# A DMA-fed encoder layer: one place per gate result, and every other weight load issued by ScalarE

## The chip, the cores and the metric

The kernel runs on the 8 cores of one Trainium2 chip. Nothing passes between the cores: each computes 64 of the 256 tokens and half of the 4096 output columns, so four groups of tokens times two halves of columns make eight cores. The metric is the device time of the slowest core, in microseconds.

## The reference

One layer of an encoder, with 256 tokens and a model width of 4096, all in float32:

- `h = rmsnorm(x)`; `q, k, v, z = h @ w_in` (4096, 1024, 1024 and 4096 columns); q and k are normalised by head; 32 query heads share 8 key heads.
- Scores within a distance of 128 tokens, less a slope times the distance, with one learned sink logit for each head; softmax; times v.
- `x1 = x + (attention * silu(z)) @ w_out`.
- The part that the change touches: `out = x1 + (p @ w_proj) * sigmoid(rmsnorm(x1) @ w_gate)`.

The core of the last line in the reference:

```python
gate = jax.nn.sigmoid((rms_norm(x, norm_g) @ w_gate).astype(jnp.float32))
return x + (p_i @ w_proj) * gate.astype(x.dtype)
```

## The kernel before

**Units.** All weights pass through the core once, as 456 units (`make_units`, L89). A unit is 128 rows of a weight: 1024 columns (512 KB) or 1536 columns (768 KB), and 512 columns (256 KB) for the last eight. Units 0 to 255 are the input projection in four phases of 64, and in them a unit "a" of 1024 columns (even numbers) alternates with a unit "b" of 1536 (odd numbers). Units 256 to 383 are `w_out`, 384 to 455 are `w_gate` with four units of `w_proj` among them. The first and second quarter of the gate's columns are made together in part 0 (from unit 384), the third in part 1 (from unit 420), the fourth in part 2 (from unit 436).

**What a unit goes through.** The sync engine (SP) loads it into a ring of 11264 columns, `raw_w` (L323). ScalarE copies it, rounded, into `w_hi` (`hi`, L417). VectorE subtracts that from the raw values and leaves the rest in `w_lo` (`lo`, L583). TensorE multiplies with both (L765 to L777 and L850 to L852). `hi(u)` waits for the unit's load and for a place in the ring of `w_hi`, which comes free when TensorE is done with a unit three or four back (`W_AFTER`). A load of unit u waits until VectorE is done with the first `RAW_AFTER[u]` units. In the input projection this is u - 7, later u - 10, and up to u - 14 among the last eight units.

**Order.** Each engine runs one list in program order over all units; attention, the sums of `x1` and the gate are put between the units by number (`phase_of`, `x1_parts_of`, `gate_part_of`). SP issues in the order of the units. For units of "a" in the first phase it first loads a tile of x (128 KB, L320) into a ring of four, and waits for three counters before it (L317 to L319).

**The gate.** The gate's columns leave in five pieces, numbers 0 to 4. For a piece, ScalarE copies the lower half of the sums out (`gate_low`, L512), VectorE adds the upper half into `gs` (`gate_sum`, L712), ScalarE applies the sigmoid in place (L520), POOL multiplies by `pj` and adds `x1` (L406, L408; VectorE for the last two, L754, L758), and SP stores it (L310). `gs` has two places and piece n uses place n % 2. Piece 2 therefore waits at L711 for the store of piece 0, and piece 4 at L575 for the stores of pieces 0 and 2. The stores of pieces 0 and 1 are issued by SP behind the load of unit 444 (`STORE_AFTER`), the others behind all loads. Piece 2's `gate_sum` stands on VectorE behind `lo(438)`, and its sigmoid on ScalarE behind `hi(440)`.

**ScalarE's own loads.** ScalarE issues eight small loads (g1 at the start, the others every second unit from unit 4 on) on a queue of its own.

Of the kernel before, what the change touches and what calls it, by code (L numbers as in the profile page):

```python
# [19 lines left out]
ALU = mybir.AluOpType  # L20
ACT = mybir.ActivationFunctionType
# [6 lines left out]
N = 512  # L28
# [9 lines left out]
OWN = SEQ * COL_HALVES // CORES  # L38
HALF = D_MODEL // COL_HALVES
KT = D_MODEL // P  # L40
# [33 lines left out]


SMALL_AT, SMALL_USED = 4, 24


@dataclass
# [39 lines left out]
UNITS, FIRST = make_units()  # L119
# [17 lines left out]
RAW_AT, RAW_AFTER = ring(RAW_COLS)  # L137
W_AT, W_AFTER = ring(W_COLS)
RAW_SEMS = max(u - after for u, after in enumerate(RAW_AFTER)) + 1
# [6 lines left out]
def encoder_layer(nc, xT, w_a, w_b, w_out, w_gate, w_proj, pT, g1T, g2T, q_gT, k_gT, sink, key_pos, own_pos, out):  # L146
    ctx = ExitStack()
    with ctx:
# [3 lines left out]
        def sem(name):  # L152
            return ctx.enter_context(nc.semaphore(name))
# [10 lines left out]
        over = sb_over("over_aT", KT * T_COLS)  # L164
# [6 lines left out]
        x1S = aT[:, :, :].rearrange("q k c -> q (k c)")[:, 0:KT * 2 * OWN].rearrange("q (k s t) -> q k s t", k=KT, s=2)  # L171
        x1, pj = over[0:OWN, 4096:8192], over[0:OWN, 8192:10240]
        low = over[0:OWN, 10240:12288].rearrange("q (b n) -> q b n", b=4)
        gs = over[0:OWN, 12288:13312].rearrange("q (b n) -> q b n", b=2)
        xg = over[:, 13312:14336].rearrange("q (c j t) -> q c j t", c=2, t=OWN)
        x1_junk = over[0:OWN, 14336:16384].rearrange("q (b n) -> q b n", b=4)

# [35 lines left out]
        ss1, ms1, r1 = p_raw[0:OWN, 0, 0:BLOCKS], p_raw[0:OWN, 1, 0:1], p_raw[0:OWN, 1, 8:9]  # L213

        ps = ctx.enter_context(nc.psum_tensor("ps", [P, 8, N], F32))


        raw_in = [sem(f"raw_in{k}") for k in range(RAW_SEMS)]
        hi_done, lo_done, unit_done = sem("hi_done"), sem("lo_done"), sem("unit_done")
# [3 lines left out]
        g1_in, vec_in, pos_in, p_in = sem("g1_in"), sem("vec_in"), sem("pos_in"), sem("p_in")  # L223
# [18 lines left out]
        pj_low, pj_ready = sem("pj_low"), sem("pj_ready")  # L242
        g_low, g_sum, g_sig, g_mul, g_out = (sem("g_low"), sem("g_sum"), sem("g_sig"), sem("g_mul"), sem("g_out"))

        stored = [sem("stored_even"), sem("stored_odd")]

        def raw(u):
            return raw_w[:, RAW_AT[u]:RAW_AT[u] + UNITS[u].cols]
# [38 lines left out]
        block = ctx.enter_context(nc.Block())  # L287


        @block.sync  # L290
        def _(sp):
            def source(unit):
                if unit.kind == "a":
                    return w_a[unit.part, unit.kt]
                if unit.kind == "b":
                    return w_b[unit.part, unit.kt]
                if unit.kind == "out":
                    return w_out[unit.part, unit.kt, unit.sub]
                if unit.kind == "proj":
                    return w_proj[unit.sub, unit.kt]  # L300
                if unit.part == 0:
                    return w_gate[unit.kt]
                block_of = w_gate[KT + (unit.part - 1) * KT // 2 + unit.kt // 2]
                return block_of[:, unit.kt % 2 * N:unit.kt % 2 * N + unit.cols]

            def store(piece):
                n = PIECE_NO[piece]
                _, lo, hi, col = piece
                sp.wait_ge(g_out, n + 1)
                sp.dma_start(out[:, col:col + hi - lo], gs[:, n % 2, 0:hi - lo]).then_inc(stored[n % 2], 16)  # L310

            for u, unit in enumerate(UNITS):
                if unit.kind == "a" and unit.part == 0:
                    kt = unit.kt
                    if kt >= X_RING:

                        sp.wait_ge(x_lo, kt - X_RING + 1)  # L317
                        sp.wait_ge(x_squared, kt - X_RING + 1)
                        sp.wait_ge(x_kept, kt - X_RING + 1)  # L319
                    sp.dma_start(x_st[:, kt % X_RING, :], xT[kt]).then_inc(x_in[kt % X_RING], 16)  # L320
                if RAW_AFTER[u] > 0:
                    sp.wait_ge(lo_done, RAW_AFTER[u])
                sp.dma_start(raw(u), source(unit)).then_inc(raw_in[u % RAW_SEMS], 16)  # L323
                if u == FIRST["gate", 1] + STORE_AFTER:
                    for piece in PIECES[0]:
                        store(piece)
            for piece in PIECES[1] + PIECES[2]:
                store(piece)
            for half in range(2):
                sp.wait_ge(stored[half], 16 * len(range(half, len(PIECE_NO), 2)))  # L330


        @block.gpsimd
        def _(pool):
# [66 lines left out]
            for piece in PIECES[0] + PIECES[1]:  # L401
                n = PIECE_NO[piece]
                _, lo, hi, col = piece
                part = gs[:, n % 2, 0:hi - lo]
                pool.wait_ge(g_sig, n + 1)
                pool.tensor_tensor(part, part, pj[:, col:col + hi - lo], ALU.mult).then_inc(g_mul, 1)  # L406
                pool.wait_ge(g_mul, n + 1)
                pool.tensor_tensor(part, part, x1[:, col:col + hi - lo], ALU.add).then_inc(g_out, 1)  # L408
# [3 lines left out]
        def _(act):  # L412
            def hi(u):
                act.wait_ge(raw_in[u % RAW_SEMS], 16 * (u // RAW_SEMS + 1))
                if W_AFTER[u] > 0:
                    act.wait_ge(unit_done, W_AFTER[u])
                nc.scalar.activation(split(w_hi, u), raw(u), ACT.Copy).then_inc(hi_done, 1)  # L417
# [95 lines left out]

            def gate_sigmoid(piece):
                n = PIECE_NO[piece]
                _, lo, hi_, _ = piece
                act.wait_ge(r1_ready, 1)
                act.wait_ge(g_sum, n + 1)
                part = gs[:, n % 2, 0:hi_ - lo]
                nc.scalar.activation(part, part, ACT.Sigmoid, scale=r1).then_inc(g_sig, 1)  # L520

            act.dma_start(g1[:, :], g1T).then_inc(g1_in, 16)
            act.wait_ge(g1_in, 16)

            def small_load(n):
                if n == 0:
# [11 lines left out]
                elif n == 6:  # L538
                    act.dma_start(p_raw[:, :, :], pT).then_inc(p_in, 16)

            for u, unit in enumerate(UNITS):
                if unit.kind == "a" and unit.part == 0:
                    token_hi(unit.kt)
                hi(u)
                if u % 2 == 0:
                    small_load(u // 2 - SMALL_AT // 2)
                if u == SMALL_USED:
                    act.wait_ge(vec_in, 64)
                    act.wait_ge(p_in, 16)
                    nc.scalar.activation(pS[:, :, 0, :], p_raw[:, :, :], ACT.Copy).then_inc(p_hi, 1)  # L550
                p, i = phase_of(u)
                if p is not None:
                    attention(p, i, u - i)
                for c, i in x1_parts_of(u):
                    x1_out(c, i)
                b = u - FIRST["proj", 0] - 6
                if 0 <= b < 4:
                    act.wait_ge(unit_done, FIRST["proj", 0] + 2 * PLE_T)
                    act.wait_ge(x1_ready, BLOCKS)
                    nc.scalar.activation(low[:, b, :], ps[BOTTOM, (6, 7, 4, 5)[b], :], ACT.Copy).then_inc(pj_low, 1)  # L560
                part, i = gate_part_of(u)
                if i == 1:
                    for k, piece in enumerate(PIECES[part]):
                        if part == 0 and k == 0:
                            act.wait_ge(pj_ready, 4)
                        gate_low(piece, u - i)
                elif i == 4:
                    for piece in PIECES[part]:
                        gate_sigmoid(piece)
            act.wait_ge(unit_done, len(UNITS))  # L570
            for piece in PIECES[2]:
                n = PIECE_NO[piece]
                bank, lo, hi_, _ = piece

                act.wait_ge(stored[n % 2], 16 * (n // 2))  # L575
                nc.scalar.activation(gs[:, n % 2, 0:hi_ - lo], ps[TOP, bank, lo:hi_], ACT.Sigmoid, scale=r1).then_inc(g_sig, 1)


        @block.vector
        def _(dve):  # L580
# [124 lines left out]

            def gate_sum(piece):
                n = PIECE_NO[piece]
                bank, lo_, hi_, _ = piece
                dve.wait_ge(g_low, n + 1)
                if n >= 2:  # L710
                    dve.wait_ge(stored[n % 2], 16 * (n // 2))  # L711
                nc.vector.tensor_tensor(gs[:, n % 2, 0:hi_ - lo_], ps[TOP, bank, lo_:hi_], low[:, n % 2, 0:hi_ - lo_], ALU.add)\  # L712
                  .then_inc(g_sum, 1)


# [31 lines left out]
            for piece in PIECES[2]:  # L747
                n = PIECE_NO[piece]
                _, lo_, hi_, col = piece
                part = gs[:, n % 2, 0:hi_ - lo_]  # L750
                if n == PIECE_NO[PIECES[2][0]]:
                    dve.wait_ge(g_out, n)
                dve.wait_ge(g_sig, n + 1)
                nc.vector.tensor_tensor(part, part, pj[:, col:col + hi_ - lo_], ALU.mult).then_inc(g_mul, 1)  # L754

                dve.wait_ge(g_out, n)
                dve.wait_ge(g_mul, n + 1)
                nc.vector.tensor_tensor(part, part, x1[:, col:col + hi_ - lo_], ALU.add).then_inc(g_out, 1)  # L758
# [247 lines left out]
```

## Time and profile before

| | before |
|---|---|
| timed runs | 863.92 and 866.93 us, median 865.43 |
| the profiled execution | 867.75 us |
| its slowest core (core 6), first to last instruction | 866.0 us |
| its cores' spans | 854.2 to 866.0 us |
| busy on core 6: PE, DVE, ACT, POOL | 722.9, 716.1, 611.2, 249.6 us |
| moved by DMA on core 6 | 276.07 MB, mean 319 GB/s |

The page gives the busy time of each engine on the slowest core, a strip of 40 equal slices with the busy share of each engine, of the 16 DMA engines and the rate that they moved, the DMA queues, the chain that ended last, and the costliest groups of instructions. PE is TensorE, DVE VectorE, ACT ScalarE and SP the sync engine; ACTq and SPq are the sides of ScalarE and of the sync engine that issue DMAs. L417 is line 417 of the kernel. An arrow `<-` names what the instruction before it waited for.

### The profile page before, as it was taken

The numbers are of one execution on the slowest core, as the hardware profiler recorded it, in microseconds if no ns is written. First come the engines' busy times: TensorE is split into PE (matmuls) and PEld (weight loads), VectorE is DVE, ScalarE is ACT, GpSimd is POOL, SyncE is SP. The second block draws the span as 40 slices with busy tenths as digits, with TensorE's granted clock in tenths as the row PEclk, the third lists the DMA queues.
The fourth block names the chain that finished last, engine by engine and source line by source line (L and its number), as shares of the span: only waits on it lengthen the run. The fifth ranks groups of instructions, "written<-read, shape, count | busy, mean of one in ns | idle before, by whom it ended". The sixth has DMA issues, their size and how long they took to land.

```text
span 866.0 us, 8535 instructions; the slowest of 8 cores (854.2 to 866.0 us)
## 1 busy us (share of the span) xinstructions
PE 722.9 (83%) x2886; PEld 502.6 (58%) x2886; DVE 716.1 (83%) x686; ACT 611.2 (71%) x693; POOL 249.6 (29%) x189
## 2 busy tenths in 40 slices
PE   4777888899999899998899998887787788777757
PEld 3555555687676667676676675455464555444424
DVE  5889999888888878878879888888878798878955
ACT  5666566687776876876776867876866686767653
POOL 2556667155031082031091131090300000020412
PEclk9999999899999999999999999999999899999988
DMA  8999999999999999999999999999999999999990
GB/s 267 321 295 330 324 330 328 335 319 339 334 335 334 331 337 330 334 339 326 339 336 328 334 336 334 329 332 325 287 315 339 318 344 318 346 315 342 318 303 27
DMA packets 71868, 276.07 MB, mean 319 GB/s; under 512 B 8784, under 2 KB 13264, under 8 KB 71824
## 3 DMA queue, kind: packets, MB, share of 16 engines
q1 hardware_dynamic: 70672, 275.28, 96.8%
q10 hardware_dynamic: 1152, 0.24, 0.2%
q8 instruction: 23, 0.38, 0.2%
q14 instruction: 21, 0.17, 0.1%
HBM read 274.97 MB, written 0.52 MB: 318 GB/s over the span
## 4 chain that ended last, share of the span: by engine, by line
DMA 63%; DVE 21%; ACT 8%; PE 6%; issue 2%; SPq 0%; ACTq 0%; DVEq 0%
DMA raw_w<-in_w_b 38%; DVE w_lo L583 17%; DMA raw_w<-in_w_out 16%; ACT w_hi L417 7%; DMA raw_w<-in_w_gate 7%; DMA out<-over_aT 2%; PE ps L765 1%; PE ps L766 1%; PE ps L850 1%; PE ps L851 1%; PE ps L852 1%; PE ps L775 1%; PE ps L776 0%; PE ps L777 0%; DVE qs L612 0%
## 5 line engine op out<-in xcount | busy, mean ns | idle before, releaser
L583 DVE TENSOR_TENSOR w_lo<-raw_w,w_hi 128x1024 fp32r<-128x1024 f32 (+1 forms) x456 | 633.1, 1411 | 125.8 <-ACT w_hi L417 123.0
L417 ACT ACTIVATE w_hi<-raw_w 128x1024 fp32r<-128x1024 f32 (+1 forms) x456 | 529.6, 1170 | 228.7 <-DMA raw_w<-in_w_b 118.2
L765 PE MATMUL ps<-w_hi,aT 128*128 128x512 f32 x608 | 254.4, 418 | 50.0 <-DVE w_lo L583 41.7
L766 PE MATMUL ps<-w_lo,aT 128*128 128x512 f32 x608 | 240.7, 396 | 0.0
L765 PEld LDWEIGHTS ps<-w_hi,aT 128*128 128x128 f32 x608 | 115.5, 190 | 123.3 <-DVE w_lo L583 94.6
L765 PE MATMUL ps<-w_hi,goS 128*128 128x512 f32 x256 | 116.2, 454 | 40.1 <-DVE w_lo L583 37.0
L775 PE MATMUL ps<-w_hi,aT 128*128 128x512 f32 x256 | 107.7, 421 | 36.3 <-DVE w_lo L583 32.0
L766 PEld LDWEIGHTS ps<-w_lo,aT 128*128 128x128 f32 x608 | 115.7, 190 | 20.4
L766 PE MATMUL ps<-w_lo,goS 128*128 128x512 f32 x256 | 105.1, 410 | 0.0
L765 PEld LDWEIGHTS ps<-w_hi,goS 128*128 128x128 f32 x256 | 50.8, 198 | 87.8 <-DVE w_lo L583 76.7
L777 PE MATMUL ps<-w_hi,aT 128*128 128x512 f32 x256 | 101.6, 397 | 0.0
L776 PE MATMUL ps<-w_lo,aT 128*128 128x512 f32 x256 | 101.5, 396 | 0.0
L775 PEld LDWEIGHTS ps<-w_hi,aT 128*128 128x128 f32 x256 | 48.6, 190 | 68.3 <-issue 43.6
L777 PEld LDWEIGHTS ps<-w_hi,aT 128*128 128x128 f32 x256 | 48.9, 191 | 11.1
L766 PEld LDWEIGHTS ps<-w_lo,goS 128*128 128x128 f32 x256 | 51.0, 199 | 7.3
L776 PEld LDWEIGHTS ps<-w_lo,aT 128*128 128x128 f32 x256 | 48.9, 191 | 7.8
L352 POOL TENSOR_TENSOR over_P<-over_P 128x256 f32<-128x256 f32 x31 | 49.4, 1594 | 2.4
L387 POOL TENSOR_TENSOR zs<-zs,qs 128x512 f32<-128x512 f32 x4 | 5.2, 1297 | 138.2 <-ACT qs L477 138.2
L364 POOL TENSOR_TENSOR rstd<-ss,mhalf 128x8 f32<-128x8 f32 x4 | 8.9, 2226 | 117.1 <-DVE ss L635 117.1
L398 POOL TENSOR_TENSOR p_raw<-p_raw,mhalf 64x1 f32<-64x1 f32 x1 | 4.9, 4896 | 116.7 <-DVE p_raw L704 116.7
L395 POOL TENSOR_TENSOR goS<-kvs,goS 128x512 fp32r<-128x512 f32 x4 | 8.8, 2202 | 84.5 <-ACT goS L484 84.5
L376 POOL TENSOR_SCALAR S<-dist,slopes 128x256 f32<-128x256 f32 x16 | 33.0, 2075 | 0.0
(123 smaller groups left out, 505.7 us busy)
## 6 DMA issues: line engine op xcount, KB each, us to landing
raw_w<-in_w_b SPq DMA_DIRECT2D x128, 768.0 KB, 12.4
raw_w<-in_w_a SPq DMA_DIRECT2D x128, 512.0 KB, 12.7
raw_w<-in_w_out SPq DMA_DIRECT2D x128, 512.0 KB, 14.9
raw_w<-in_w_gate SPq DMA_DIRECT2D x60, 512.0 KB, 14.7
S<-in_xT SPq DMA_DIRECT2D x32, 128.0 KB, 13.9
raw_w<-in_w_proj SPq DMA_DIRECT2D x4, 512.0 KB, 15.0
raw_w<-in_w_gate SPq DMA_DIRECT2D x8, 256.0 KB, 9.5
out<-over_aT SPq DMA_DIRECT2D x3, 128.0 KB, 16.0
```

The source lines that it names most:

```text
L352: pool.tensor_tensor(sq_sum, sq_sum, x_sq[:, kt % 2, :], ALU.add).then_inc(own_squares, 1)
L364: pool.tensor_tensor(rstd[:, :], ss[:, :], mhalf[:, :], ALU.pow).then_inc(rstd_ready, 1)
L376: last = pool.tensor_scalar(S[:, j, :], dist[:, :], slopes[:, p * PAIRS + j:p * PAIRS + j + 1], None, ALU.mult)
L395: pool.tensor_tensor(goS[:, p * HEADS:(p + 1) * HEADS, 1, :], go.rearrange("q (h t) -> q h t", t=OWN), goS[:, p * HEADS:(p + 1) * HEADS, 0 ...
L417: nc.scalar.activation(split(w_hi, u), raw(u), ACT.Copy).then_inc(hi_done, 1)
L583: nc.vector.tensor_tensor(split(w_lo, u), raw(u), split(w_hi, u).bitcast(F32), ALU.subtract).then_inc(lo_done, 1)
L765: nc.tensor.matmul(ps[:, bank, :], stationary, split(w_hi, u, col, N), start=first, stop=False)
L766: return nc.tensor.matmul(ps[:, bank, :], stationary, split(w_lo, u, col, N), start=False, stop=last)
L775: nc.tensor.matmul(ps[:, t, :], top, whi, start=kt == 0, stop=False)
L776: nc.tensor.matmul(ps[:, t, :], top, wlo, start=False, stop=False)
L777: nc.tensor.matmul(ps[:, t, :], rest, whi, start=False, stop=kt == KT - 1)
L850: nc.tensor.matmul(where, x1S[:, k, 0, :], whi, start=k == 0, stop=False)
```

## The change

It has three parts.

1. `gs` becomes 2048 columns wide, at an unused place of the same memory, and each piece lies at its own column. The waits for earlier stores (L575, L710 and L711) go; one counter of stores is left, which SP waits for at the end.
2. SP issues the loads of even units alone. ScalarE issues those of odd units on its own queue. The first four (units 1, 3, 5, 7) are issued at its start. Load v is issued behind `hi(RAW_AFTER[v] + 2)`, after a wait for the same counter `lo_done >= RAW_AFTER[v]` that SP would have waited for.
3. ScalarE's wait for g1 stands behind these first four loads.

```diff
-        gs = over[0:OWN, 12288:13312].rearrange("q (b n) -> q b n", b=2)
+        gs = over[0:OWN, 16384:18432]
...
-                if RAW_AFTER[u] > 0:
-                    sp.wait_ge(lo_done, RAW_AFTER[u])
-                sp.dma_start(raw(u), source(unit)).then_inc(raw_in[u % RAW_SEMS], 16)
+                if u % 2 == 0:
+                    if RAW_AFTER[u] > 0:
+                        sp.wait_ge(lo_done, RAW_AFTER[u])
+                    sp.dma_start(raw(u), source(unit)).then_inc(raw_in[u % RAW_SEMS], 16)
...
+            def odd_loads(places):
+                for v in range(1, len(UNITS), 2):
+                    if places(RAW_AFTER[v]):
+                        if RAW_AFTER[v] > 0:
+                            act.wait_ge(lo_done, RAW_AFTER[v])
+                        act.dma_start(raw(v), source(UNITS[v])).then_inc(raw_in[v % RAW_SEMS], 16)
+
+            odd_loads(lambda after: after == 0)
+            act.wait_ge(g1_in, 16)
             for u, unit in enumerate(UNITS):
                 if unit.kind == "a" and unit.part == 0:
                     token_hi(unit.kt)
                 hi(u)
+                odd_loads(lambda after: after > 0 and after == u - LOADS_BEHIND)
...
-                act.wait_ge(stored[n % 2], 16 * (n // 2))
-                nc.scalar.activation(gs[:, n % 2, 0:hi_ - lo], ps[TOP, bank, lo:hi_], ACT.Sigmoid, scale=r1).then_inc(g_sig, 1)
+                nc.scalar.activation(gs[:, col:col + hi_ - lo], ps[TOP, bank, lo:hi_], ACT.Sigmoid, scale=r1).then_inc(g_sig, 1)
...
                 dve.wait_ge(g_low, n + 1)
-                if n >= 2:
-                    dve.wait_ge(stored[n % 2], 16 * (n // 2))
-                nc.vector.tensor_tensor(gs[:, n % 2, 0:hi_ - lo_], ps[TOP, bank, lo_:hi_], low[:, n % 2, 0:hi_ - lo_], ALU.add)\
+                nc.vector.tensor_tensor(gs[:, col:col + hi_ - lo_], ps[TOP, bank, lo_:hi_], low[:, n % 2, 0:hi_ - lo_], ALU.add)\
                   .then_inc(g_sum, 1)
```

`LOADS_BEHIND` is 2.

## Rows read from the trace of the kernel before

**Rows 1.** The page, core 6: DMA strip and rate in 40 slices, main queue.

```profile
DMA  8999999999999999999999999999999999999990
GB/s 267 321 295 330 324 330 328 335 319 339 334 335 334 331 337 330 334 339 326 339 336 328 334 336 334 329 332 325 287 315 339 318 344 318 346 315 342 318 303 27
q1 hardware_dynamic: 70672, 275.28, 96.8%
```

**Rows 2.** Stretches: length, busy us by engine, granted clock, DMA share, GB/s.

```profile
200.00:240.00 40.00, 37.79 (x162) 27.74 (x161) 34.14 (x33) 28.06 (x30) 7.37 (x5) 1.00 1.00 334
600.00:640.00 40.00, 32.05 (x135) 21.78 (x134) 30.63 (x33) 31.74 (x40) 7.33 (x5) 0.96 1.00 294
720.00:760.00 40.00, 30.90 (x112) 18.14 (x112) 33.48 (x34) 30.41 (x34) 0.01 (x1) 1.00 1.00 334
```

**Rows 3.** Who waited for whom: us in total, times, longest us.

```profile
ACT w_hi L417 <- DMA raw_w<-in_w_b: 118.2, 110, 2.9
...
DVE over_aT L712 <- DMA out<-over_aT: 8.4, 1, 8.4
...
SPq L323 <- DVE w_lo L583: 642.9, 436, 6.9
```

**Rows 4.** VectorE's, ScalarE's and SP's instructions from 809 us on: start, us, what.

```profile
828.85 1.23 DVE L583 TENSOR_TENSOR w_lo<-raw_w,w_hi 128x1024 fp32r<-128x1024 f32 x1 [0.64 <-ACT w_hi L417]
838.45 0.68 DVE L712 TENSOR_TENSOR over_aT<-ps,over_aT 64x512 f32<-64x512 f32 x1 [8.38 <-DMA out<-over_aT]
...
809.27 1.06 ACT L417 ACTIVATE w_hi<-raw_w 128x1024 fp32r<-128x1024 f32 x1 [0.19 <-DMA raw_w<-in_w_gate]
...
831.41 1.06 ACT L417 ACTIVATE w_hi<-raw_w 128x1024 fp32r<-128x1024 f32 x1 [1.21 <-DMA raw_w<-in_w_gate]
...
822.00 1.32 SPq L310 DMA_DIRECT2D out<-over_aT  x2
```

**Rows 5.** Stretches of the end, columns as in rows 2.

```profile
820.00:830.00 10.00, 8.54 (x33) 4.87 (x31) 7.43 (x7) 6.99 (x8) 0.00 (x0) 1.00 1.00 306
830.00:840.00 10.00, 1.60 (x6) 0.73 (x6) 1.62 (x3) 2.02 (x4) 0.00 (x0) 0.80 0.95 316
840.00:850.00 10.00, 9.68 (x31) 5.39 (x32) 8.68 (x8) 7.04 (x7) 9.23 (x2) 0.69 0.42 147
850.00:860.00 10.00, 10.00 (x45) 5.86 (x44) 6.38 (x10) 4.62 (x8) 0.00 (x0) 1.00 0.06 15
```

**Rows 6.** The chain that ended last, its end: start, us, what.

```profile
840.32 0.69 PE ps L850
841.01 0.43 PE ps L851
...
860.92 0.25 PE ps L852
```

**Rows 7.** DMA issues: size each, us from issue to landing; 180:240, 165:180, then all.

```profile
raw_w<-in_w_b SPq DMA_DIRECT2D x16, 768.0 KB, 12.2
...
raw_w<-in_w_b SPq DMA_DIRECT2D x4, 768.0 KB, 9.6
...
out<-over_aT SPq DMA_DIRECT2D x2, 64.0 KB, 2.0
g<-in_g1T ACTq DMA_DIRECT2D x1, 16.0 KB, 3.1
g<-in_g2T ACTq DMA_DIRECT2D x1, 16.0 KB, 7.3
```

**Rows 8.** One DMA issued by ScalarE beside its activation, and that group in all.

```profile
16.62 1.06 ACT L417 ACTIVATE w_hi<-raw_w 128x1024 fp32r<-128x1024 f32 x1
16.63 0.34 ACTq L527 DMA_DIRECT2D g<-in_g2T  x1
...
L417 ACT ACTIVATE w_hi<-raw_w 128x1024 fp32r<-128x1024 f32 (+1 forms) x456 | 529.6, 1170 | 228.7 <-DMA raw_w<-in_w_b 118.2
```

**Rows 9.** Core 0 from 590 us on, columns as in rows 2.

```profile
590.00:600.00 10.00, 7.85 (x28) 4.32 (x26) 8.71 (x11) 8.16 (x11) 0.00 (x0) 1.00 1.00 350
```

More of the change, by code:

```diff
@@ L76 @@
 SMALL_AT, SMALL_USED = 4, 24
+LOADS_BEHIND = 2
 @dataclass
@@ L243, in encoder_layer @@
         g_low, g_sum, g_sig, g_mul, g_out = (sem("g_low"), sem("g_sum"), sem("g_sig"), sem("g_mul"), sem("g_out"))
-        stored = [sem("stored_even"), sem("stored_odd")]
+        stored = sem("stored")
         def raw(u):
@@ L287, in encoder_layer, with source @@
         block = ctx.enter_context(nc.Block())
+        def source(unit):
+            if unit.kind == "a":
+                return w_a[unit.part, unit.kt]
+            if unit.kind == "b":
+                return w_b[unit.part, unit.kt]
+            if unit.kind == "out":
+                return w_out[unit.part, unit.kt, unit.sub]
+            if unit.kind == "proj":
+                return w_proj[unit.sub, unit.kt]
+            if unit.part == 0:
+                return w_gate[unit.kt]
+            block_of = w_gate[KT + (unit.part - 1) * KT // 2 + unit.kt // 2]
+            return block_of[:, unit.kt % 2 * N:unit.kt % 2 * N + unit.cols]
         @block.sync
         def _(sp):
[L292 to L304, printed above, removed]
             def store(piece):
@@ L309, in store @@
                 sp.wait_ge(g_out, n + 1)
-                sp.dma_start(out[:, col:col + hi - lo], gs[:, n % 2, 0:hi - lo]).then_inc(stored[n % 2], 16)
+                sp.dma_start(out[:, col:col + hi - lo], gs[:, col:col + hi - lo]).then_inc(stored, 16)
             for u, unit in enumerate(UNITS):
@@ L328, in _ @@
                 store(piece)
-            for half in range(2):
-                sp.wait_ge(stored[half], 16 * len(range(half, len(PIECE_NO), 2)))
+            sp.wait_ge(stored, 16 * len(PIECE_NO))
         @block.gpsimd
@@ L403, in _ @@
                 _, lo, hi, col = piece
-                part = gs[:, n % 2, 0:hi - lo]
+                part = gs[:, col:col + hi - lo]
                 pool.wait_ge(g_sig, n + 1)
@@ L515, in gate_sigmoid @@
                 n = PIECE_NO[piece]
-                _, lo, hi_, _ = piece
+                _, lo, hi_, col = piece
                 act.wait_ge(r1_ready, 1)
                 act.wait_ge(g_sum, n + 1)
-                part = gs[:, n % 2, 0:hi_ - lo]
+                part = gs[:, col:col + hi_ - lo]
                 nc.scalar.activation(part, part, ACT.Sigmoid, scale=r1).then_inc(g_sig, 1)
             act.dma_start(g1[:, :], g1T).then_inc(g1_in, 16)
-            act.wait_ge(g1_in, 16)
             def small_load(n):
@@ L572, in _ @@
                 n = PIECE_NO[piece]
-                bank, lo, hi_, _ = piece
-                act.wait_ge(stored[n % 2], 16 * (n // 2))
-                nc.scalar.activation(gs[:, n % 2, 0:hi_ - lo], ps[TOP, bank, lo:hi_], ACT.Sigmoid, scale=r1).then_inc(g_sig, 1)
+                bank, lo, hi_, col = piece
+                nc.scalar.activation(gs[:, col:col + hi_ - lo], ps[TOP, bank, lo:hi_], ACT.Sigmoid, scale=r1).then_inc(g_sig, 1)
         @block.vector
@@ L707, in gate_sum @@
                 n = PIECE_NO[piece]
-                bank, lo_, hi_, _ = piece
+                bank, lo_, hi_, col = piece
                 dve.wait_ge(g_low, n + 1)
-                if n >= 2:
-                    dve.wait_ge(stored[n % 2], 16 * (n // 2))
-                nc.vector.tensor_tensor(gs[:, n % 2, 0:hi_ - lo_], ps[TOP, bank, lo_:hi_], low[:, n % 2, 0:hi_ - lo_], ALU.add)\
+                nc.vector.tensor_tensor(gs[:, col:col + hi_ - lo_], ps[TOP, bank, lo_:hi_], low[:, n % 2, 0:hi_ - lo_], ALU.add)\
                   .then_inc(g_sum, 1)
@@ L749, in _ @@
                 _, lo_, hi_, col = piece
-                part = gs[:, n % 2, 0:hi_ - lo_]
+                part = gs[:, col:col + hi_ - lo_]
                 if n == PIECE_NO[PIECES[2][0]]:
```

## The prediction

> **What bounds the kernel now.** I read the strip of 40 slices first: the 16 DMA engines are busy at nine tenths or more in 38 of them, and the queue of the weight loads alone takes 96.8% of their span [rows 1]. The stretches say it more sharply: from 200 to 240 us and from 720 to 760 us the DMA share is 1.00 and the rate is 334 GB/s, though PE is busy 37.79 of 40 us in one and 30.90 in the other [rows 2]. The rate does not follow the arithmetic, so the transfer of the weights sets the pace. The table of waits agrees: ScalarE waits 118.2 us for loads of `in_w_b`, 110 times. SP waits for VectorE 436 times, which is only the ring being full ahead of a saturated queue [rows 3].
>
> The exception is the end. There the table of waits has one wait of 8.4 us: VectorE at L712 for a store [rows 3]. VectorE ends `lo(438)` at 830.08 us, and its next instruction starts at 838.45, because the store of piece 0, issued at 822.00 behind some ten loads, only then has landed [rows 4]. Meanwhile PE is busy 1.60 of 10 us; then it runs through 10.00 of 10 us while DMA falls to a share of 0.42 and 0.06 [rows 5]. So the last 20 us are no longer paced by transfers: the data is there and PE is late.
>
> **Term 1, the wait at L711 goes.** `hi(440)` starts at 831.41 us, right behind its load [rows 4], so units up to 440 have landed by then. Units 441 to 455 are left: seven of 512 KB and eight of 256 KB. Loads paced ScalarE before that at (831.41 - 809.27) / 13 = 1.70 us for each 512 KB, over 14 units of which the first and the last are in [rows 4]. At that pace the last lands at 831.4 + 7 x 1.70 + 8 x 0.85 = 850.1 us. Behind it come half a `hi`, half a `lo` and three matmuls, about 0.6 + 0.6 + 0.7 us from halves of the 1.06 and 1.23 us [rows 4] and 0.23 to 0.25 us each [rows 6], with hand-overs 2.3 us. From the end of the last matmul (861.17) to the end of the span (866.0) are 4.8 us [rows 6], which stay. The new span is 850.1 + 2.3 + 4.8 = 857.2, that is 8.8 us less. Six matmuls of a unit take 1.4 us at 0.23 each, under the 1.70 of a load, so PE keeps up. The first matmuls after the stall ran at 0.43 us, a granted clock at the lower level (0.69 of full speed on average from 840 to 850) [rows 5, 6]; without a stall of 8 us that has no cause either, and this is inside the 8.8.
>
> Bounds of this term. By bytes alone, what moved after 830 us (316, 147 and 15 GB/s over 10 us each and a little, 4.9 MB [rows 5]) would take 14.6 us at 334 GB/s, so DMA would be done at 844.6 and the span would be 851.7: 14.3 us gained. If the units of half size came no faster than 1.70 us each, the last would land at 856.9 and the gain would be 2.0 us. I take 8.8, because the pace of whole units as they landed is the nearest row to how they will land. The wait at L575 for piece 4 is not seen to hold anything, as ScalarE's wait there is for PE; it counts nothing. Store 0 itself stays in SP's queue, and nobody waits for it now before the end. If that cover were gone, the price would be its 16 us of landing, but the last stores stand behind it by far (849 us and later).
>
> **Term 2, ScalarE issues 228 loads.** One costs 0.34 us of its issuing side, and the one that shows lies under the 1.06 us of the activation that was handed over just before [rows 8]. So 228 x 0.34 = 78 us lie under 529.6 us of activations. I count nothing. If the cover fails, they still go into ScalarE's 228.7 us of idle time before L417, nearly all of it waiting for loads. The loads of SP become fewer, which gives nothing, since SP waited all along.
>
> **Term 3, the added wait on ScalarE.** Behind `hi(u)` it waits for `lo(u - 3)`. The next `hi(u + 1)` waits in any case for PE to be done with unit u - 3 in the input projection, which itself needed `lo(u - 3)`; so there it holds nothing longer. Later, `hi(u + 1)` waits for unit u - 4 instead, and the added wait asks for one `lo` more, 1.23 us of VectorE's, which is behind by one or two units only. Queued behind it are `hi(u + 1)` and through it `lo`, PE and SP. I count 0, at most some tenths in the 12 places where VectorE has gate or x1 work.
>
> **Term 4, odd loads leave later.** SP issued a load as soon as `lo(v - 8)` was done in the input projection; ScalarE does at the start of `hi(v - 5)`. A pair of units (768 and 512 KB, 1.31 million bytes) takes 3.9 us at 334 GB/s, so an odd load has a lead of 9.8 us in place of some 12.2 us (its landing now [rows 7]). What matters is whether the engines run dry. When v is issued, v - 4 to v - 1 are on their way: two of 768 KB and two of 512 KB, 7.9 us of work. A lone small transfer needs 2.0 us to land [rows 7], so there are 5.9 us to spare; if the two even ones have come in early, 4.7 us are queued and 2.7 are to spare. The deepest dip of the queue now is after the first phase, where loads land in 9.6 us and not 12.2 [rows 7], 2.6 us. That is just covered. In `w_out` and the gate the lead stays eight units, 12.6 us. I take 0, with 3 phase changes x 2.6 = 8 us as the upper bound. Below, SP no longer holds weight loads of odd units back behind the tiles of x; the page's first slices move 267, 321 and 295 GB/s [rows 1], and a gain of 1 or 2 us is possible there. I leave it out.
>
> **Term 5, the rate with two queues.** Both queues are served by the same 16 engines, and the rows give them no idle time: share 1.00 at 334 GB/s, and share 1.00 even at 294 GB/s [rows 2]. What limits lies behind the engines' queues, so I take 0. The bounds: the best stretch of 40 slices is 346 GB/s [rows 1], and 350 on core 0 for 10 us [rows 9]; the worst with a full share is 287 to 294 [rows 1, 2], for one or two slices. Neither lasts. The Trainium skill (DMA: Bandwidth & Descriptors, Issuing engines are not separate DMA queues) speaks against this part of the change: DMAs interleave on the same engines whoever starts them, and a second issuer saves issue time only; by that rule too the term is 0.
>
> **Sum.** 866.0 - 8.8 = 857.2 us of span. The profiled execution took 867.75, 1.75 more than its span, which gives 858.9. It stood 2.3 us over the median of the two timed runs (865.43). Against that median the forecast is 856.6; I say **857 us**, 1.0% faster.
>
> **Rivals.**
> - *The feed runs thin (slower).* If the engines take turns between the two queues, SP's even loads (40% of the bytes in the input projection) get more than their share, land early and gain nothing, as the units are used in order, while the odd ones queue behind each other. Then the 2.7 us of term 4 hold. A small load beside the full queue took 7.3 us against 3.1 at the start [rows 7], a spread of 4.2 us; 2.7 us are short of this by 1.5. If that is lost in one pair of six (21 of 128) it is 32 us: 857 + 32 = 889. It decides from 17 pairs on (26 us more than the forecast), which is over 2% slower. Against it stands that the dip after phase one left the share at 1.00. The Trainium skill (DMA: Bandwidth & Descriptors, Queues, rings and completion order) says that an engine takes turns between the queues that have work, a packet each; by this rule the early landing of even loads is to be expected, and the delay of odd ones with it. 0.11.
> - *The same in small.* Only the phase changes and some pairs lose, 4 to 20 us; the gain of the end is cancelled: 861 to 877. 0.20.
> - *Two queues raise the rate.* At 346 GB/s [rows 1] in place of 334, 276 MB take 798 us and not 826: 28 us less, about 830; at 340 they take 15 less, 842. For it: single slices show that the memory can give this. Against: the neighbouring slices are lower by as much. The Trainium skill (HBM Reference, Specifications (TRN2)) has about 358 GB/s for each of two cores that stream together; by that figure the estimate would be 55 us less. No row here reaches it. 0.13.
> - *The stall was covered.* DMA paces the end anyway, as in the lower bound of term 1, and the change does next to nothing: 861 to 866. 0.10.
> - *The forecast*, 849 to 861, with terms 2 to 5 near zero. 0.46.
>
> **How the numbers follow.** A difference of 2%, 17 us, is about what can be told from none; the bounds are 848 and 883. Faster by more is the third rival, 0.13. Slower by more is the first, 0.11. The rest is 0.76. The range reaches from 844, which takes in the third rival's weak end and the byte bound of term 1 (851), to 877, the end of the second rival: about 0.2 is left out.
>
> **What would show it.** Right: L712 waits for no store; DMA shares of 1.00 until about 845 us, and the chain's last 20 us made of loads and not of matmuls back to back; PE's clock not at the lower level near the end. Term 4: odd loads land sooner after issue (8 to 10 us in the input projection) and the share stays 1.00; under 0.97 there means the first or the second rival, as would waits for `in_w_b` over 200 us with none for `in_w_a`. Term 2: ScalarE's activations start no later behind an issue. Term 5: the stretch from 200 to 240 us outside 330 to 338 GB/s refutes it. The forecast is wrong if the time of the middle, up to 800 us, moves by more than 5 us either way.

## The result, and the profile after

The changed kernel takes 861.60 us (median of 29 runs, 859.24 to 866.98), the kernel before 866.48 us (median of 28). The ratio is 0.9951 with a 95% interval of 0.9939 to 0.9963: about 4.2 us faster, clear of noise, under the 2% line, and half of the 8.4 us that I forecast (857 against 865.43). The forecast of size missed.

Cores of the profiled execution after: us from first to last instruction and granted clock of TensorE (866.98 us in all, the slowest of the 29 runs, so its total is not compared).

```profile
core 0: 865.2 us, clock 0.884
...
core 6: 856.6 us, clock 0.940
...
die 0 (median of its cores): 862.9 us, clock 0.879
die 1 (median of its cores): 856.7 us, clock 0.964
```

Core 0 runs the end, from 840 us on, at 0.81 of the full clock, so I read the end on core 6 also, where it is 1.00. The DMA queues of the page, core 0:

```profile
q10 hardware_dynamic: 33984, 152.30, 53.3%
q1 hardware_dynamic: 37840, 123.22, 43.6%
```

The two queues together have 96.9% of the engines' span, as the one had before [rows 1]. ScalarE's has the greater part of the bytes, since the 768 KB units are odd.

Waits, core 0 after: us in total, times, longest.

```profile
ACT w_hi L421 <- DMA raw_w<-in_w_b: 103.0, 75, 3.7
ACT w_hi L421 <- DMA raw_w<-in_w_out: 50.6, 47, 4.5
ACT w_hi L421 <- DMA raw_w<-in_w_a: 36.8, 22, 3.6
ACT w_hi L421 <- DMA raw_w<-in_w_gate: 28.9, 26, 1.8
```

And two of the same list before, which the rows ahead of the prediction do not have:

```profile
ACT w_hi L417 <- DMA raw_w<-in_w_out: 46.2, 87, 2.7
ACT w_hi L417 <- DMA raw_w<-in_w_gate: 21.9, 38, 1.2
```

The 8.4 us of VectorE's wait for a store [rows 3] is gone from the list. The other thing to see is in the counts. Before, ScalarE waited 87 times for `in_w_out`, 0.53 us each, and 38 times for `in_w_gate`, 0.58 each. Now it waits 47 and 26 times, 1.1 us each. The sum is nearly the same and the number about half: units come in pairs. The semaphores of the loads say the same: from unit 260 to 430 on core 0 an odd unit and the even one behind it land 0.3 us apart at the median.

The timeline of ScalarE at the end, core 6 after, shows the pairs and the last landing (start, us, what, and in brackets the wait before it):

```profile
818.10 1.07 ACT L421 ACTIVATE w_hi<-raw_w 128x1024 fp32r<-128x1024 f32 x1 [0.90 <-DMA raw_w<-in_w_gate]
818.11 0.34 ACTq L549 DMA_DIRECT2D raw_w<-in_w_gate  x1
819.07 1.04 ACT L421 ACTIVATE w_hi<-raw_w 128x1024 fp32r<-128x1024 f32 x1
821.31 1.06 ACT L421 ACTIVATE w_hi<-raw_w 128x1024 fp32r<-128x1024 f32 x1 [1.20 <-DMA raw_w<-in_w_gate]
...
836.27 1.99 ACT L421 ACTIVATE w_hi<-raw_w 128x1024 fp32r<-128x1024 f32 x2
840.68 6.41 ACT L421 ACTIVATE w_hi<-raw_w 128x1024 fp32r<-128x1024 f32 x10 [2.41 <-DMA raw_w<-in_w_gate]
851.59 0.83 ACT L587 ACTIVATE over_aT<-ps,p_raw 64x256 f32<-64x256 f32 x2 [4.50 <-PE ps L861]
```

One unit is waited for and the next follows at once. The DMA issue at 818.11 does not delay the activation at 819.07: term 2 was right. And then the last ten units, two of 512 KB and all eight of 256 KB, are copied back to back behind one wait of 2.41 us. They do not all land at 840.68: units 446 and 447 do, and the small ones follow in pairs, one pair each 1.3 us, until 845.9. PE needs 1.4 us for each of the two and 0.7 for each of the eight, 8.4 us, a little more than the transfers take, so from 840.68 on the end is PE's. The chain of core 0 after, whose granted clock is 0.81 there, ends in the same way, from the third row on with matmuls one behind the other until 860.11:

```profile
839.45 1.07 ACT w_hi L421
840.54 2.23 DVE w_lo L594
842.82 0.49 PE ps L859
...
860.11 0.28 PE ps L861
860.41 0.48 ACT over_aT L587
```

Stretches of core 0 after, the columns as in [rows 2]:

```profile
155.00:180.00 25.00, 21.43 (x86) 16.66 (x85) 21.76 (x22) 19.94 (x33) 1.99 (x1) 0.91 0.96 299
200.00:240.00 40.00, 40.00 (x160) 33.59 (x159) 34.43 (x31) 28.99 (x32) 6.24 (x3) 0.81 1.00 331
720.00:760.00 40.00, 35.82 (x132) 24.03 (x131) 33.58 (x32) 30.38 (x39) 0.00 (x0) 0.81 0.99 331
```

The rate in the middle is what it was (331, before 334 [rows 2]), even at the lower clock. Behind the first phase the DMA engines are no longer full: 0.96 and 299 GB/s here, and a share of 0.89 to 0.99 over the eight cores, 0.95 in the mean. Before, all eight were at 0.99 or 1.00; core 6 had this:

```profile
155.00:180.00 25.00, 22.07 (x83) 16.92 (x82) 20.62 (x21) 19.20 (x34) 1.98 (x1) 0.86 1.00 329
```

### The profile page after: what moved, and what is told of

It is laid out like the page before. It is cut to its first block, busy times and chain, and to the rows that moved or that the text cites. A ratio compares the mean times of both kernels' runs of the same rounds, so it can differ in the third digit from the quotient of the medians.

```text
span 865.2 us, 8532 instructions; the slowest of 8 cores (849.7 to 865.2 us)
## 1 busy us (share of the span) xinstructions
PE 747.8 (86%) x2886; PEld 543.5 (63%) x2886; DVE 713.5 (82%) x686; ACT 597.7 (69%) x693; POOL 266.2 (31%) x189
## 4 chain that ended last, share of the span: by engine, by line
DMA 57%; PE 24%; DVE 12%; ACT 5%; issue 2%; SPq 0%; ACTq 0%; DVEq 0%
DMA raw_w<-in_w_out 20%; DMA raw_w<-in_w_b 19%; DMA raw_w<-in_w_gate 12%; DVE w_lo L594 9%; PE ps L774 6%; PE ps L775 6%; DMA raw_w<-in_w_a 6%; ACT w_hi L421 3%; PE ps L784 3%; PE ps L786 3%; PE ps L785 3%; PE ps L859 1%; PE ps L861 1%; PE ps L860 1%; DVE aT L598 1%
## 5 line engine op out<-in xcount | busy, mean ns | idle before, releaser
L421 ACT ACTIVATE w_hi<-raw_w 128x1024 fp32r<-128x1024 f32 (+1 forms) x456 | 516.3, 1165 | 244.5 <-DMA raw_w<-in_w_b 103.0
L774 PE MATMUL ps<-w_hi,aT 128*128 128x512 f32 x608 | 262.6, 432 | 36.3 <-DVE w_lo L594 28.4
L775 PE MATMUL ps<-w_lo,aT 128*128 128x512 f32 x608 | 251.4, 413 | 0.0
L774 PEld LDWEIGHTS ps<-w_hi,aT 128*128 128x128 f32 x608 | 123.1, 202 | 99.7 <-DVE w_lo L594 69.0
L774 PE MATMUL ps<-w_hi,goS 128*128 128x512 f32 x256 | 124.2, 485 | 30.2 <-DVE w_lo L594 27.7
L784 PE MATMUL ps<-w_hi,aT 128*128 128x512 f32 x256 | 109.3, 427 | 43.1 <-DVE w_lo L594 40.0
L775 PEld LDWEIGHTS ps<-w_lo,aT 128*128 128x128 f32 x608 | 123.9, 204 | 21.7
L775 PE MATMUL ps<-w_lo,goS 128*128 128x512 f32 x256 | 113.9, 445 | 0.0
L786 PE MATMUL ps<-w_hi,aT 128*128 128x512 f32 x256 | 104.1, 406 | 0.0
L785 PE MATMUL ps<-w_lo,aT 128*128 128x512 f32 x256 | 104.1, 406 | 0.0
L774 PEld LDWEIGHTS ps<-w_hi,goS 128*128 128x128 f32 x256 | 56.6, 221 | 73.2 <-DVE w_lo L594 61.7
L784 PEld LDWEIGHTS ps<-w_hi,aT 128*128 128x128 f32 x256 | 50.8, 198 | 72.1 <-issue 51.7
L775 PEld LDWEIGHTS ps<-w_lo,goS 128*128 128x128 f32 x256 | 58.1, 227 | 7.5
L786 PEld LDWEIGHTS ps<-w_hi,aT 128*128 128x128 f32 x256 | 50.9, 199 | 11.1
L785 PEld LDWEIGHTS ps<-w_lo,aT 128*128 128x128 f32 x256 | 51.0, 199 | 8.2
L349 POOL COPY xo<-S 128x64 f32<-128x64 f32 x32 | 41.0, 1282 | 38.1 <-DMA S<-in_xT 38.0
## 6 DMA issues: line engine op xcount, KB each, us to landing
raw_w<-in_w_b ACTq DMA_DIRECT2D x128, 768.0 KB, 10.7
raw_w<-in_w_a SPq DMA_DIRECT2D x128, 512.0 KB, 10.9
```

The source lines that it names most:

```text
L349: pool.tensor_copy(xo[:, kt, :], x_in_slot[:, 0:OWN]).then_inc(x_kept, 1)
L774: nc.tensor.matmul(ps[:, bank, :], stationary, split(w_hi, u, col, N), start=first, stop=False)
L775: return nc.tensor.matmul(ps[:, bank, :], stationary, split(w_lo, u, col, N), start=False, stop=last)
L784: nc.tensor.matmul(ps[:, t, :], top, whi, start=kt == 0, stop=False)
L785: nc.tensor.matmul(ps[:, t, :], top, wlo, start=False, stop=False)
L786: nc.tensor.matmul(ps[:, t, :], rest, whi, start=False, stop=kt == KT - 1)
```

## The experiments

Theory A: the end gives what term 1 said, and the split of the loads takes half of it back. Rival B: the end gives only 4 or 5 us, and the split costs nothing. Each kernel has a kernel before beside it on its chip; chips differ (its medians were 872.68, 860.32, 869.75 and 870.60 us), so kernels are compared within a group or by ratio.

**Group 1: the halves of the change, and the lead.** Places only (e1) is the change with this undone:

```diff
-                if u % 2 == 0:
-                    if RAW_AFTER[u] > 0: ...
+                if RAW_AFTER[u] > 0: ...
...
-            odd_loads(lambda after: after == 0)
...
-                odd_loads(lambda after: after > 0 and after == u - LOADS_BEHIND)
```

> Only the places of the gate results; all loads stay on SP. Theory A (the end gives about 9 us as forecast, and the split of the loads costs the rest): 8 to 9 us under the kernel before, ratio 0.990, faster than the full change by 4 us. Theory B (the end was sized too large, and the split costs nothing): 4 to 5 us under the kernel before, ratio 0.995, the same as the full change.

Measured: 864.42 us, ratio 0.9919 (0.9899 to 0.9938). 7 us gained by the ratio, 8.3 by the medians: nearer to theory A, and theory B's 0.995 lies outside the interval.

Queues only (e2) is the change with the two places of `gs` and their waits put back:

```diff
-        gs = over[0:OWN, 16384:18432]
+        gs = over[0:OWN, 12288:13312].rearrange("q (b n) -> q b n", b=2)
...
+                if n >= 2:
+                    dve.wait_ge(stored[n % 2], 16 * (n // 2))
```

> Only the split of the loads; the gate results keep two places and the waits for stores. Theory A: 3 to 5 us over the kernel before, ratio 1.004 to 1.006. Theory B: ratio 1.000, within 1 us. If the split gains by itself (a store that lands sooner in a shorter queue), 2 to 4 us under.

Measured: 876.30 us, ratio 1.0048 (1.0029 to 1.0066). The split costs 4 us by itself. Rival B falls.

```diff
-LOADS_BEHIND = 2
+LOADS_BEHIND = 1
```

> The full change with LOADS_BEHIND = 1: odd loads leave one unit sooner, and ScalarE waits for a later subtraction. If late odd loads leave the DMA engines dry after the phases (share 0.92 at 165 to 180 us), this gives 1 to 3 us back against the full change, and the share there rises over 0.95. If the added wait on ScalarE is what costs, it gets slower by 2 us or more. If neither costs (theory B), no difference.

Measured: 872.47 us, ratio 0.9994 (0.9973 to 1.0015). An earlier issue does not help; it is nearer to costing. The ratio lies above all three of the full change (0.9951, 0.9952 and 0.9974, on other chips), though it overlaps with the interval of the last. The dip behind the first phase stays (a share of 0.95 in the mean of eight cores), and ScalarE now waits for VectorE:

```profile
ACT aT L425 <- DVE w_lo L594: 5.9, 6, 1.4
```

The list of the full change has no such line. With `LOADS_BEHIND = 4`:

> The full change with LOADS_BEHIND = 4: odd loads leave two units later. Late loads as the cost: 5 to 20 us slower than the full change, DMA share well under 0.97 in the input projection. Theory B, lead is ample: within 1 us of the full change.

Measured: 884.52 us, ratio 1.0154 (1.0126 to 1.0181). Here the lead is too short, and it shows where I had looked for it. Waits and a stretch, slowest core:

```profile
ACT w_hi L421 <- DMA raw_w<-in_w_b: 170.5, 103, 5.4
...
155.00:180.00 25.00, 20.89 (x89) 15.83 (x90) 21.73 (x23) 18.05 (x30) 0.88 (x1) 1.00 0.87 292
```

**Group 2: where the split costs.** All four have the places of the change. The full change again (e5):

> The full change unchanged, as the mark for the runs beside it. From the first runs: ratio 0.995 to the kernel before.

Measured: 857.04 us, ratio 0.9952 (0.9936 to 0.9968). Then the split by units (`v >= 8 * KT` in e6, `v < 8 * KT` in e7, and SP takes what ScalarE leaves):

```diff
-                    if places(RAW_AFTER[v]):
+                    if places(RAW_AFTER[v]) and v >= 8 * KT:
```

> The full change, but units 0 to 255 (the input projection, lead of five units for odd loads) are all loaded by SP; ScalarE issues odd loads from unit 257 on (lead of eight). Theory late (the loads issued late in the input projection cost the 4 us): ratio as places only, 0.991 to 0.992. Rival turns (taking turns between two queues costs wherever two queues are loaded): 0.993 to 0.994, between the two. Rival end (the split costs at the end of the kernel, where units land in pairs): 0.995.

Measured: 856.38 us, ratio 0.9945 (0.9929 to 0.9961), as the full change.

> The full change, but ScalarE issues only the odd loads of units 0 to 255, SP all the others. Theory late: as the full change, 0.995 to 0.996. Rival turns: 0.993 to 0.994. Rival end: as places only, 0.991 to 0.992.

Measured: 853.49 us, ratio 0.9915 (0.9899 to 0.9931), as places only on the other chips (0.9919 before, 0.9913 and 0.9891 below). My own explanation by late loads in the input projection falls with this pair: there the split costs little, though the share dips behind the phases. The greater part of the price is behind unit 256: e6 is 2.9 us over e7 on the same chip. In e8 one queue issues as late as the two would:

```diff
+                    if u % 2:
+                        k = RAW_AFTER[u] + LOADS_BEHIND
+                        sp.wait_ge(hi_done, k)
+                        sp.wait_ge(raw_in[k % RAW_SEMS], 16 * (k // RAW_SEMS + 1))
+                        if W_AFTER[k] > 0:
+                            sp.wait_ge(unit_done, W_AFTER[k])
```

> Places only, all loads on SP in their order, but SP holds back each odd load until ScalarE would have issued it (waits for the copy of unit RAW_AFTER + 1, the load of unit RAW_AFTER + 2 and its place in w_hi). One queue, the lateness of two. Theory late: as the full change or worse, 0.995 to 1.000, with DMA shares under 0.97 after the first phase. Rival turns: as places only, 0.991 to 0.992.

Measured: 854.86 us, ratio 0.9934 (0.9910 to 0.9957), between the two, and no decision by time: lateness alone, in one queue, may be worth 1 or 2 us. The share behind the first phase dips with one queue too (0.96 in the mean of the cores), so the dip comes from the late issue and not from the second queue. Its end looks like one queue (below).

**Group 3: the end or the middle.** Places only beside the full change:

> Places only, all loads on SP, beside the full change on one chip. From the first run: ratio 0.992.

Measured: 863.02 us, ratio 0.9913 (0.9886 to 0.9939).

> The full change. From the runs so far: ratio 0.995, and 11 us from the last landing of a weight to the end, against 9.2 where the last units stand in one queue.

Measured: 867.60 us, ratio 0.9974 (0.9955 to 0.9994). f3 limits ScalarE to `v < FIRST["gate", 2]`, f4 to `8 * KT <= v < FIRST["gate", 2]`:

> The full change, but the last 20 units (from 436 on) are all loaded by SP. Theory end (two queues at the end let the last ten units come in at once, and PE works them off afterwards): about 2 us under the full change, ratio 0.993, and 9 us from the last landing to the end; what is then left against places only is the price of the split before unit 436. Theory late (loads of the input projection): no difference to the full change.

Measured: 864.00 us, ratio 0.9943 (0.9917 to 0.9969).

> ScalarE issues only odd loads from 257 to 435 (w_out and the first parts of the gate), SP all the others, so that neither the input projection nor the end is split. Theory end: as places only, 0.991 to 0.992. If two queues cost wherever both are loaded, 0.994.

Measured: 863.26 us, ratio 0.9921 (0.9896 to 0.9946). The middle is free within the noise. Taking the last 20 units off the second queue gives back 3.6 of the 4.6 us between f2 and f1 by the medians, and 2.7 of 5.3 by the ratios. What is left for the split before is 1.0 or 2.6 us, inside the noise of about 2.5 us for such a difference. The same span of ScalarE's timeline in f2 and in f3, slowest cores. f2:

```profile
842.82 1.06 ACT L421 ACTIVATE w_hi<-raw_w 128x1024 fp32r<-128x1024 f32 x1 [1.46 <-DMA raw_w<-in_w_gate]
843.79 1.04 ACT L421 ACTIVATE w_hi<-raw_w 128x1024 fp32r<-128x1024 f32 x1
845.21 1.06 ACT L421 ACTIVATE w_hi<-raw_w 128x1024 fp32r<-128x1024 f32 x1 [0.38 <-DMA raw_w<-in_w_gate]
848.79 6.37 ACT L421 ACTIVATE w_hi<-raw_w 128x1024 fp32r<-128x1024 f32 x10 [2.51 <-DMA raw_w<-in_w_gate]
860.87 0.83 ACT L587 ACTIVATE over_aT<-ps,p_raw 64x256 f32<-64x256 f32 x2 [5.71 <-PE ps L861]
```

f3:

```profile
843.26 1.06 ACT L421 ACTIVATE w_hi<-raw_w 128x1024 fp32r<-128x1024 f32 x1 [0.27 <-DMA raw_w<-in_w_gate]
845.15 1.06 ACT L421 ACTIVATE w_hi<-raw_w 128x1024 fp32r<-128x1024 f32 x1 [0.83 <-DMA raw_w<-in_w_gate]
846.65 1.06 ACT L421 ACTIVATE w_hi<-raw_w 128x1024 fp32r<-128x1024 f32 x1 [0.44 <-DMA raw_w<-in_w_gate]
847.94 5.78 ACT L421 ACTIVATE w_hi<-raw_w 128x1024 fp32r<-128x1024 f32 x9 [0.22 <-DMA raw_w<-in_w_gate]
857.58 0.83 ACT L587 ACTIVATE over_aT<-ps,p_raw 64x256 f32<-64x256 f32 x2 [3.86 <-PE ps L861]
```

With one queue the units of 512 KB come one by one with waits of 0.2 to 0.8 us. The last row of copies holds nine, but these units do not come in a bunch either: by their semaphores the eight small ones land one each 0.65 us, which is about what the copy of one takes, so that the row has no gap. With two queues 2.51 us pass without a unit, and then 446 and 447 land within half a microsecond. The same unit has to be compared: from the start of the copy of unit 446 to the end of the span it is 16.8 us in f2 (865.6 - 848.79) and 15.7 in f3 (862.4 - 846.65).

**Group 4: the end alone.**

> Only the last 20 units (from 436 on) are split between the two queues, SP loads all others. Theory end: the whole price of the split at the end shows, 2.5 to 3.5 us over places only beside it (ratio 0.995), and the last ten activations of ScalarE stand back to back behind one wait. Rival (the price at the end needs the two queues to have been in use before): as places only, 0.991 to 0.992.

> Places only, all loads on SP, as the mark for the two kernels beside it on this chip: ratio 0.991 to 0.992 to the kernel before.

> The full change with the stores of pieces 0 and 1 behind all loads (STORE_AFTER = 35). If the two stores of 128 KB in SP's queue are what delays the last even loads, 2 to 3 us under the full change, 0.992. If it is the two queues themselves, 0.995 to 0.997, as the full change.

Measured: g1 864.87 us, ratio 0.9929 (0.9904 to 0.9954); g2 861.47 us, ratio 0.9891 (0.9865 to 0.9917); g3 864.71 us, ratio 0.9932 (0.9906 to 0.9959). Splitting the last 20 units alone costs 3.4 us against places only beside it, as theory end says. The copies on the slowest cores, g1 and then g2:

```profile
832.24 1.06 ACT L421 ACTIVATE w_hi<-raw_w 128x1024 fp32r<-128x1024 f32 x1 [2.65 <-DMA raw_w<-in_w_gate]
847.84 6.18 ACT L421 ACTIVATE w_hi<-raw_w 128x1024 fp32r<-128x1024 f32 x10 [2.04 <-DMA raw_w<-in_w_gate]
...
844.24 1.06 ACT L420 ACTIVATE w_hi<-raw_w 128x1024 fp32r<-128x1024 f32 x1 [0.23 <-DMA raw_w<-in_w_gate]
845.50 5.83 ACT L420 ACTIVATE w_hi<-raw_w 128x1024 fp32r<-128x1024 f32 x9 [0.19 <-DMA raw_w<-in_w_gate]
```

Here the order of arrival is seen at its worst. ScalarE's queue holds no weight loads when the split begins, and on this core unit 437 lands at 823.61, before unit 433 (823.80) and 8.6 us before unit 436 (832.21), which is used first and lands only then (the first row). In the mean of eight cores the last load lands at 848.5 us in g1 and 847.9 in g2, nearly the same, but the copy of unit 446 starts at 844.7 against 841.3, 3.4 us later. The full change does not have this beginning, since its two queues are both full by then; so g1 shows what the order can cost, and the size for the full change is that of f2 to f3.

The stores (`STORE_AFTER = 35` in g3) are not settled. Its ratio lies under the three of the full change (0.9951, 0.9952, 0.9974) with overlapping intervals, so up to 1 or 2 us may be theirs, and it stays 3.2 us over g2. Its trace speaks for the stores: in it the copy of unit 446 is as far ahead of the last landing as with one queue (next table).

Last, numbers for the end in each trace, worked out from the semaphores of the loads and the copies as means of eight cores, in us: from the landing of the last weight load to the end of the core's span; from the start of the copy of unit 446, the last but one of 512 KB, to that landing; and from this start to the end.

| end of the weights loaded by | kernels | last landing to end | copy of 446 to last landing | copy of 446 to end |
|---|---|---|---|---|
| one queue, no wait for stores | e1, f1, g2, e7, e8, f3, f4 | 8.8, 9.8, 9.2, 8.6, 9.2, 8.9, 9.1 | 7.0, 6.8, 6.6, 7.6, 7.1, 7.1, 7.0 | 15.8, 16.6, 15.8, 16.2, 16.3, 16.0, 16.1 |
| two queues, no wait for stores | full (three traces), e6, e3, e4, g1 | 10.7, 10.9, 10.9, 10.8, 11.0, 10.1, 12.4 | 5.4, 5.7, 5.3, 4.9, 4.9, 6.6, 3.8 | 16.1, 16.6, 16.2, 15.7, 15.9, 16.7, 16.3 |
| two queues, stores behind all loads | g3 | 10.4 | 6.7 | 17.1 |
| waiting for stores | before, e2 | 17.6, 18.1 | 1.4, 0.4 | 18.9, 18.5 |

(f1's trace has one die at a clock of 0.82, the source of its 9.8.) From the copy of unit 446 on, every kernel without the wait needs about 16 us, split or not. What differs is where this copy stands against the transfers. With one queue unit 446 is in use 7 us before the last load lands; in the full change it comes 5.3 to 5.7 us before it, because the unit behind it was loaded beside it. This is some 1.7 us of the price. e8 shows that late issue does not lengthen the end. The stores of pieces 0 and 1, which stand in SP's queue ahead of unit 446, may be a part of it: without them (g3) the second column is that of one queue, though the third is longer. The timed difference is 3.6 us for f2 to f3 (2.7 by the ratios); where the other 1 to 2 us lie stays open.

## Why the prediction was right or wrong

*What bounds the kernel* was right: the queues' share, the rate of the middle and the slowness of the kernel with `LOADS_BEHIND = 4` all say that transfers set the pace.

*Term 1*, the wait at L711, was right in its cause and nearly in its size. I took 8.8 us; places only gained 7.0, 7.6 and 9.5 us (ratios 0.9919, 0.9913, 0.9891 of 870 us or so), 8.0 in the mean. Two parts of its working were off and nearly cancel, which is luck. The whole units came at 1.7 us each, as I took it, but the eight small ones at 0.65 us and not 0.85, so the last landing was about 17.5 us behind the copy of unit 440 and not 18.7. PE needs 0.7 us for a small unit: slower than they land, so it falls behind, and the end came 9.1 us after the last landing and not 2.3 + 4.8 = 7.1. For the same reason one of my signs did not come: in g2 the chain leaves the loads at 842.96, 17 us before the end, and runs through matmuls back to back from 845.33 to 855.2.

*Term 2* was right: activations start on time beside an issue (818.11 and 819.07 above).

*Term 3*, the added wait, was taken at nothing and was not measured by itself. The full change does not show it in its list of waits (f2's trace has it once, 1.9 us). With the wait one unit tighter, e3, ScalarE waits for VectorE 6 times, 5.9 us in all, and the ratio is the higher one; that this wait is the reason is argued only.

*Term 4*, late odd loads, was small but not nothing. Its step "that is just covered" failed: the share did not stay at 1.00 behind the first phase (0.92 from 165 to 180 us on core 0; 0.95 in place of 1.00 in the mean of the cores from 155 to 180, which is about 25 x 0.05 = 1.2 us as an estimate). The odd loads did land sooner after their issue (10.4 us for `in_w_b` from 180 to 240 us). The runs price the split before unit 436 at 0 to 2.6 us (f3 to f1), within my upper bound of 8. With two units less of lead (e4) the kernel is 1.5% slower than the one before, so the margin was thin, as I had worked out.

*Term 5* is the step that failed. The split of the loads was put at zero and costs 3.6 us alone (e2, 4.2 by the ratio) and 4.6 on top of the places (f2 to f1, 5.3 by the ratios). I asked only what two queues do to the rate, found nothing (right: 331 GB/s, and the split of the middle is free within the noise), and left out the order in which units land. I had written in the first rival that with two queues even and odd units would not come in their order of use, and looked for its price in the input projection alone. The greater part lies in the last 20 units, 2.7 to 3.6 us by f2 to f3, and g1 against g2 confirms that a split there costs even alone. That the order of arrival is the reason is shown in the traces for some 1.7 us; the part of the two stores in SP's queue, and that of the late issue (e8), stay open. The Trainium skill (DMA: Bandwidth & Descriptors, Issuing engines are not separate DMA queues) says that loads from two engines run on the same DMA engines and interleave; the traces agree, with a number of waits about halved and each twice as long.

*Sum.* 8.8 was 8.0, and the split took 3.6 to 5.3: 2.7 to 4.4 us are left, against 4.2 measured. The time, 861.60, fell in the range, at the lower edge of the rival "the same in small" (861 to 877), for which I had 0.20, with its mechanism in the wrong place. It lies in the rival "the stall was covered" (861 to 866) as well, but there the mechanism is refuted by e1. Neither the faster rival nor the slower one came. My sign for the middle cannot be read from this pair: the copy of unit 384 starts 4.3 us later after than before (741.5 against 737.2, means of eight cores), but the traced execution after was itself 5.4 us over its median.

Of the kernels run, the change with its first part alone is the best: it was the faster in both groups where it stood beside a kernel with a split end, by 4.6 us (f1 to f2) and 3.4 us (g2 to g1), and on the first chip it stood at 0.9919 where the split alone was at 1.0048.

## What to carry to other kernels

In a kernel bound by transfers, look for the stall behind the last loads: a wait that falls some 35 us before the end costs nearly its whole length, because what it delays is not hidden by any transfer. A stream of loads that is used in order is best left on one queue where it ends; splitting it over two issuers gave no rate here and changed the order of arrival, so that the unit that is needed next comes later, with its successor beside it, and the compute behind it starts later. When a change has two halves, price each half at the end of the kernel as well as in its steady part.

## What the runs showed of the hardware

Two queues from two engines, each loaded, did not raise the rate of a core (331 against 334 GB/s at a DMA share of 1.00). A queue that starts empty beside a full one overtakes it: in g1 unit 437, issued by ScalarE 3.1 us behind unit 436 on SP's queue (816.08 against 812.94), landed 8.6 us before it. A short tile issued by ScalarE waits longer once its queue carries weights too: the 0.5 KB of `in_q_gT` took 7.4 us to land before and 11.9 after, in the mean of eight cores. The chips differ more than the change: the same kernel took 860.32 us on one and 872.68 us on another.
